# Modulation units two by two in the weight stream and on TensorE, ahead of each even weight unit

## The diff under test

The places of modulation units 32 to 91 and of weight units 6 to 65 change: the stream held one modulation unit and one weight unit in turn, and now holds two modulation units and two weight units in turn. On TensorE both modulation products of a pair are formed ahead of the even weight unit, and none ahead of the odd one. The collection of a group stays in the middle of the same (odd) weight unit.

```diff
@@ mod_place
-    return u + u // 8 + (u % 8 >= 4) if u < 32 else 2 * u - 26 if u < 92 else u + 74
+    if u < 32:
+        return u + u // 8 + (u % 8 >= 4)
+    return u + 6 + (u - 32) // 2 * 2 if u < 92 else u + 74
@@ weight_place
-    return 2 * n + 27 if n < PAIRS else n + 92 if n < AHEAD else n + MODS
+    return n + 34 + (n - 6) // 2 * 2 if n < PAIRS else n + 92 if n < AHEAD else n + MODS
@@ mod_beside
                 if n % 4 == 2:
                     pe.wait_ge(mod_done, group)
-                mod_product(26 + n, 1)
+                if n % 2 == 0:
+                    for u in range(26 + n, 28 + n):
+                        mod_product(u, 1)
                 if n % 4 == 1:
                     return lambda: mod_collect(group, 1)
```

## What the kernel has to compute

```python
for l in range(DEPTH):                                             # DEPTH = 2
    sh_l, sc_l, g_l = jnp.split(jax.nn.silu(c) @ w_mod[l] + b_mod[l], 3, axis=-1)
    sh_c, sc_c, g_c = jnp.split(jax.nn.silu(c_ctx) @ w_mod[l] + b_mod[l], 3, axis=-1)
    hl = xl * (1.0 + sc_l[:, None, :]) + sh_l[:, None, :]
    hc = xc * (1.0 + sc_c) + sh_c
    parts_l = jnp.split(hl @ w_in[l], SPLIT_POINTS, axis=-1)
    ...                                                            # attention, convolution, pooling
    xl_new = _layernorm(DEEPNORM_ALPHA * xl + g_l[:, None, :] * out_l, ln_g[l], ln_b[l])
...
# second block: h @ w_in_2, two attentions, two projections, w_out_2, MLP (w_up_2, w_down_2), RMS norms
```

## Baseline

| what | value |
|---|---|
| time, median of 3 runs | 3083.69 us (3081.81 to 3084.27) |
| time of the profiled execution, and its span | 3077.12 us, 3075.2 us |
| TensorE matmul busy | 2944.2 us, 96% of the span |
| VectorE, ScalarE busy | 1838.4 us (60%), 1277.7 us (42%) |
| chain that ended last | PE 89%, DVE 5%, DMA 2%, ACT 2%, issue 1% |
| granted TensorE clock, 150 to 970 us | 1.00 |
| TensorE idle before modulation products, on loads of the stream | 30.4 us in 16 waits |
| ScalarE idle before line 557 on loads of the stream, 150 to 968 us | 340.5 us in 50 waits |
| loads of the stream, 857 to 871 us | 2, median 6.1 us to landing |
| rate of the loads while busy, 60 to 90 us | mostly 377 to 470 GB/s |

### Profiler output for the unedited kernel

The page is one execution under the profiler, slowest core; times in us unless marked ns, Lnnn a source line. Parts: engine busy times, 40 slices in busy tenths (PEclk is TensorE's granted clock), DMA queues, the critical chain, the costliest instruction groups (busy, mean ns, idle before and its releaser), DMA issues.

```text
span 3075.2 us, 41869 instructions
## 1 busy us (share of the span) xinstructions
PE 2944.2 (96%) x15206; PEld 2402.6 (78%) x15206; DVE 1838.4 (60%) x2995; ACT 1277.7 (42%) x1945; POOL 128.8 (4%) x180
## 2 busy tenths in 40 slices
PE   6899999999999699999997999999999999999998
PEld 2677777777777488888785888888888888888886
DVE  2234445454654646777887577777777556565564
ACT  2223233332332334444554544445556435444453
POOL 0000010101000200100101000000000000000000
PEclk7899999999999899999998999999999999999999
DMA  9634434434344323433453444454445455555553
GB/s 374 266 144 157 165 138 164 164 140 163 151 176 181 123 82 124 152 138 138 147 178 113 176 164 178 156 177 162 164 165 204 166 192 188 192 190 191 191 191 123
DMA packets 75567, 518.94 MB, mean 169 GB/s; under 512 B 8736, under 2 KB 11296, under 8 KB 13856
## 3 DMA queue, kind: packets, MB, share of 16 engines
q1 hardware_dynamic: 71296, 505.44, 44.7%
q0 software_dynamic: 2688, 8.91, 0.8%
q10 hardware_dynamic: 1440, 2.60, 0.2%
HBM read 514.82 MB, written 2.10 MB: 168 GB/s over the span
## 4 chain that ended last, share of the span: by engine, by line
PE 89%; DVE 5%; DMA 2%; ACT 2%; issue 1%; ACTq 0%; DVEq 0%; POOLq 0%; POOL 0%
PE bank L1704 24%; PE bank L1707 12%; PE bank L1694 9%; PE bank L1696 9%; PE bank L1695 9%; PE bank L2015 4%; PE bank L2017 4%; PE bank L2016 4%; PE bank L1726 3%; PE bank L1727 3%; PE bank L1728 3%; PE bank L1737 3%; DVE w_lo L996 2%; DMA raw<-stream 2%; PE bank L1814 1%
## 5 line engine op out<-in xcount | busy, mean ns | idle before, releaser
L996 DVE TENSOR_TENSOR w_lo<-raw,w_hi 128x1024 fp32r<-128x1024 f32 x768 | 925.8, 1223 | 652.1 <-ACT w_hi L557 651.5
L557 ACT ACTIVATE w_hi<-raw 128x1024 fp32r<-128x1024 f32 x768 | 806.9, 1056 | 833.0 <-DMA raw<-stream 344.9
L1694 PE MATMUL bank<-x,w_hi 128*128 128x512 f32 x1152 | 457.6, 397 | 4.5 <-DVE x L1045 3.7
L1695 PE MATMUL bank<-x,w_hi 128*128 128x512 f32 x1152 | 449.1, 390 | 0.0
L1696 PE MATMUL bank<-x,w_lo 128*128 128x512 f32 x1152 | 449.0, 390 | 0.0
L1704 PE MATMUL bank<-xs,w_hi 128*128 128x512 f32 x1536 | 394.2, 399 | 13.5 <-DVE xs L1045 13.5
L568 ACT ACTIVATE z<-bank 128x512 f32<-128x512 f32 x272 | 162.7, 598 | 487.3 <-PE bank L1707 275.7
L1704 PEld LDWEIGHTS bank<-xs,w_hi 128*128 128x128 f32 x1536 | 278.0, 190 | 65.5 <-issue 13.9
L1694 PEld LDWEIGHTS bank<-x,w_hi 128*128 128x128 f32 x1152 | 216.3, 188 | 96.1 <-issue 51.8
L1704 PE MATMUL bank<-mlp_x,w_hi 128*128 128x512 f32 x1024 | 257.3, 393 | 0.3 <-DVE w_lo L996 0.3
L1696 PEld LDWEIGHTS bank<-x,w_lo 128*128 128x128 f32 x1152 | 216.3, 188 | 46.5
(11 more groups left out here) (269 smaller groups left out, 3295.5 us busy)
## 6 DMA issues: line engine op xcount, KB each, us to landing
raw<-stream SPq DMA_DIRECT2D x480, 1024.0 KB, 4.8
res<-tokens POOLq DMA_DIRECT2D x8, 512.0 KB, 8.3
work<-tokens POOLq DMA_DIRECT2D x16, 256.0 KB, 6.5
out<-res SPq DMA_DIRECT2D x8, 256.0 KB, 3.1
gain_sb<-final_gain ACTq DMA_DIRECT2D x1, 1024.0 KB, 6.7
table_sb<-tables ACTq DMA_DIRECT2D x1, 640.0 KB, 6.3
pool_sb<-pool_w POOLq DMA_DIRECT2D x8, 64.0 KB, 3.6
work<-lam_in ACTq DMA_DIRECT2D x1, 256.0 KB, 2.9
```

The lines of the kernel that those rows point to most:

```text
L557: own.inc(act.activation(w_hi[:, 2 * unit.parity + g, :], raw[:, unit.slot, g * HALF:(g + 1) * HALF], ACT.Copy), hi_done, 2 * unit.number ...
L996: own.inc(dve.tensor_tensor(w_lo[:, n, :], raw[:, unit.slot, g * HALF:(g + 1) * HALF], w_hi[:, n, :].bitcast(F32), ALU.subtract), lo_done, ...
L1694: pe.matmul(bank[:, :], hi, operand[:, k, 0, :], start=k == 0, stop=False)
L1695: pe.matmul(bank[:, :], hi, operand[:, k, 1, :], start=False, stop=False)
```

## A guess before measuring

TensorE was taken to bound the changed stretch, about 150 to 970 us. Pairs -10 us, copies +14 us and loads +2 us gave +5 to +6 us: 3089 us, 8 times in 10 between 3080 and 3100.

## Timing with the edit

Change in run time: +0.27%.

| kernel | median us (lowest to highest, runs) | ratio to before, 95% interval |
|---|---|---|
| before | 3082.1 (3080.09 to 3084.75, 10) | |
| after | 3091.6 (3085.51 to 3094.11, 10) | 1.0027 [1.0017, 1.0037] |

The change made the kernel slower by 0.27%, some 8 us by the ratio; the medians lie 9.5 us apart. In the code after, a line of `product` has a number two higher than before (L1694 is now L1696), and so has each line behind it up to the diff's last part; the modulation matmul is L1739 instead of L1737.

What follows compares the result with a forecast made beforehand.

Steps and rivals of the forecast that it cites:

- What was saved: TensorE, 30 pairs: one product costs about 0.86 us, leaving and re-entering the weight stream 0.34 us; 10 us saved.
- What a bare copy costs: TensorE at odd units with nothing between: 0.97 us lost to ScalarE's 0.60 us bank copy and its signals.
- the count: 13 bare units: two of six odd slots in each of four rounds, and five units of the output projection.
- What attention work covers: First layer: attention work hides the copy behind most even slots; four more units lose about 0.35 us each.
- Later loads: Load of unit n+2, rounded ahead of the copy, third in queue, some 2.6 us later; 2 us put on it.
- The way to 3103 us: Strongest slower case: the later load holds the copy back by 1 us or more at every bare unit.

## Review

### Why the prediction was right, and where its terms were off

The forecast was 3089 us, within 3080 to 3100 us, with chances of 0.50 for a change within 0.2% and 0.44 for a kernel slower by more. Measured were 3091.6 us and +0.27%: inside the range, on the slower side of that bound, though the interval of the ratio (1.0017 to 1.0037) reaches across it. The mechanism was the one that was forecast; the terms that were off were small, and all of them were too favourable.

**Main cause.** The modulation product that stood ahead of each odd weight unit hid ScalarE's copy of the one PSUM bank; with both products ahead of the even unit, TensorE waits for that copy wherever no attention work covers it (a bare odd unit). That happens at 13 units and costs 0.98 us at each, some 12.7 us, more than the pairs save. Three runs show it. With the stream order put back and the pairs kept, the kernel was still 0.19% slower than before (3088.93 against 3083.08 us), with a wait of 0.73 us at each of the 13 bare odd units. With the pairs and the changed stream kept, but another bank for the five odd units of the output projection, it was back at the time of before (ratio 0.9995), and TensorE went through those units without a gap. And where the single products of the kernel before were only moved behind the first three matmuls of their units, it took 31.4 us longer (3114.47 against 3083.08 us). The Trainium skill, Perfetto Trace Analysis, section Matmuls, says that independent matmul groups should rotate through different PSUM banks, so that the evacuation of one overlaps the matmuls of the next; the run with another bank agrees, with 9.5 us won over the ten units of the output projection.

**What was saved.** The forecast put a single modulation product at 1.20 us and a pair at 2.06 us, so 0.34 us saved per pair. The pair took 2.07 us, so this term held where the odd product had stood alone between two weight units.

**What a bare copy costs.** It was taken from the one place before the change where two units followed each other with nothing between: 0.97 us. After the change a bare odd unit lost 0.98 us. This term held, and so did the count. Units 8 to 55 are four rounds of twelve, each with the same attention work; two odd units are bare in each of them, and five in the output projection.

**What attention work covers.** Here the sum was too low. By its terms each round came to +0.25 us (two bare copies, one partly hidden, six pairs), so to +1 us for all four; by the starts of the copies with the old stream order it was +0.78 us in a round, +3.1 us for all four (the last round took 0.5 us more, with the spell at the lower clock ahead of the output projection). Two places of each round make the difference. Behind the attention scores the copy was hidden, as assumed, but leaving out the product there gave back only 0.99 us of the 1.20 us, so that the two units around that place gained 0.06 us instead of 0.34 us. Behind four short transposes the copy was partly hidden, as assumed, but the two units around that place lost 0.23 us instead of about nothing.

**Later loads.** They were put at 2 us. The mechanism was right: the split of unit n+2 stands ahead of the copy of unit n in ScalarE's program, and its load was third in the burst instead of second. The size was too small, and the spread of it not seen. In the profiled executions the step from the old to the changed stream was 5.1 us (11.18 against 6.07 us over units 8 to 66). Of these, 2.9 us are the late copies ahead of units 59, 61 and 63 (1.67, 0.67 and 0.56 us), about 1.6 us the spell at the lower clock behind the longest of them, and 0.6 us lie spread over the units up to 56. In the timed medians, each against before, the step was some 3.7 us (9.5 against 5.85 us), and the intervals of the two ratios overlap. The way to 3103 us that the forecast named, a copy held back by 1 us or more at every bare unit, did not come true: it was so at one of the 13.

So the main terms were right, and the missing part is some 2 us of cover and between 1.5 us (medians) and 3 us (profile) of late loads. How much of either a single execution pays isn't settled by the runs: the times of the kernel after spread over 8.6 us.

### What to carry to other kernels

Work on another bank that stands between two products can be worth more as the cover of a copy than the turns that are saved by gathering it; ask first which wait it hides, and find the place in the trace where it is absent to get the price. Where one accumulation bank is used over and over, try a second bank for every other unit: in the output projection it took away both the wait for the copy and what delayed the copy, 9.5 us over ten units. In a program that runs in order, don't put work that waits for a load ahead of the copy that another engine waits for (here it held the copy back by some 1.7 us at the worst unit), or else keep the load's place in the queue.

### What the runs showed of the hardware

An idle time of 2.41 us on TensorE, after matmuls without a gap, was followed by matmuls at 1.2 GHz (granted clock 0.51 of full speed), 0.43 us from start to start, for 3.5 us in the kernel after (892.17 to 895.67 us). Longer waits did not always do so: before the change, 3.73 us of idle time ahead of unit 56, the first of the output projection, were followed by matmuls 0.23 to 0.24 us apart from the second on. With another bank for the odd units, a wait of 2.9 us at that place passed without a drop as well, while in the kernel after the wait at the same place, 2.9 us too, was followed by seven matmuls 0.43 us apart. The bare copies, 0.7 us of idle time each, left the clock at its full level wherever they stood alone. Why one wait is followed by a drop and the other is not isn't shown here.
